# Another source buffer for the fourth bf16 row copy behind the second LayerNorm

## The edit

For groups 0 to 2, the bf16 copy of row tile 3 behind the second LayerNorm is written to `xbf(0)`, and stored from there. The copies of tiles 0 to 2, the copy of the last group, and the order of all instructions stay as they are.

```diff
             def fin_at(g, q):
                 if q < 3:
                     return xbf(4 + q), [xbf_t[4 + q]]
                 if g == NG - 1:
                     return xt[:, 11, 0:512].bitcast(BF16), [xt_t[11]]
-                return pmb[:, 0, :, :].rearrange("p a b -> p (a b)"), pm_t[0]
+                return xbf(0), [xbf_t[0]]
```

## The program it belongs to

```python
u = x @ w_in + b_in                       # conformer | q | k | v
mix = concat(conformer_conv(u_conv), sliding_window_sink_attention(q, k, v)) @ w_out
x = layer_norm(ALPHA * x + mix, g_ln1, b_ln1)
x = layer_norm(ALPHA * x + memory_cross_attention(x, mem, w_q, w_kv, w_o), g_ln2, b_ln2)
x = layer_norm(ALPHA * x + hierarchical_moe(x, ...), g_ln3, b_ln3)   # 16 experts, top 2 of one group

def memory_cross_attention(x, mem, w_q, w_kv, w_o):   # 4 heads of 256, 256 memory tokens
    s = einsum('bshd,bmhd->bhsm', q, k) * 256 ** -0.5
    return einsum('bhsm,bmhd->bshd', softmax(s), v).reshape(B, S, D) @ w_o
```

## The kernel as it stood

| what | value |
|---|---|
| median of 3 runs | 1095.43 us (1088.0 to 1097.87) |
| the profiled execution | 1098.76 us, span 1096.2 us (core 1, the slowest) |
| spans of the 8 cores | 1064.2 to 1096.2 us |
| TensorE busy | 868.4 us, 79% of the span |
| VectorE, ScalarE, GpSimd busy | 42%, 39%, 12% |
| chain that ended last, by engine | PE 68%, DMA 16%, DVE 8%, ACT 3% |
| of this, `DMA x2b<-pmb` | 4% |
| ScalarE's wait for that store, in one piece | 15.2, 15.0, 21.8, 23.1, 20.9, 22.7, 21.5, 21.9 us on cores 0 to 7 |
| `DMA sb<-wbf` (expert weights), longest pieces in the chain of core 1 | 28.13 us at 751.25, 35.73 us at 806.48 |

### Its profile

How to read it: one execution, slowest core, us unless ns; L and a number is a source line. 1 busy time by engine, 2 the same in 40 slices (tenths; PEclk the granted TensorE clock), 3 DMA queues, 4 the chain that set the end, 5 groups by cost and what they waited for, 6 DMA issues and landing times.

```text
span 1096.2 us, 13252 instructions; the slowest of 8 cores (1064.2 to 1096.2 us)
## 1 busy us (share of the span) xinstructions
PE 868.4 (79%) x4558; PEld 416.5 (38%) x4558; DVE 458.6 (42%) x841; ACT 431.7 (39%) x741; POOL 132.5 (12%) x177
## 2 busy tenths in 40 slices
PE   3999999999969899389989951999887999990000
PEld 0545445444424344144344420455343555540000
DVE  4414114131147573245555558233122333334997
ACT  1445445454354753335447340333222333332221
POOL 3011011010122000000000001111111111106600
PEclk9999999999989988678799985999888999996555
DMA  9999989799999999999394894699999945557997
GB/s 133 170 130 112 132 106 127 114 110 144 162 177 200 153 111 150 146 145 197 68 166 141 123 222 154 203 299 293 331 320 279 301 146 139 131 219 246 331 317 294
DMA packets 49264, 203.96 MB, mean 186 GB/s; under 512 B 5616, under 2 KB 6128, under 8 KB 47664
## 3 DMA queue, kind: packets, MB, share of 16 engines
q0 software_dynamic: 26880, 99.20, 58.5%
q1 hardware_dynamic: 22320, 103.92, 28.0%
HBM read 325.10 MB, written 83.36 MB: 373 GB/s over the span
## 4 chain that ended last, share of the span: by engine, by line
PE 68%; DMA 16%; DVE 8%; ACT 3%; issue 3%; POOL 2%; DVEq 0%; POOLq 0%; SPq 0%; ACTq 0%
PE ps L254 45%; PE ps L1332 13%; PE ps L1359 6%; DMA sb<-wbf 6%; DMA ring<-Yd,posi 4%; DMA x2b<-pmb 4%; POOL ring L1431 2%; DMA win<-w_in 2%; PE ps L1321 2%; PE ps L1348 1%; DVE xt L801 1%; DVE qm L888 1%; PE ps L844 1%; PE ps L925 1%; DVE xt L794 1%
## 5 line engine op out<-in xcount | busy, mean ns | idle before, releaser
L1332 PE MATMUL ps<-sb,xgT 128*128 x752 | 186.4, 393 | 19.2 <-DMA sb<-wbf 13.8
L1332 PEld LDWEIGHTS ps<-sb,xgT 128*128 128x128 bf16 x752 | 73.3, 101 | 103.7 <-issue 31.7
L254 PE MATMUL ps<-xb,win 128*128 128x512 bf16 x416 | 95.8, 390 | 18.5 <-DMA win<-w_in 18.5
L254 PE MATMUL ps<-hbuf,diag 128*128 128x512 bf16 x496 | 109.4, 379 | 0.0
L1359 PE MATMUL ps<-sb,hT 128*128 x376 | 88.8, 379 | 1.8 <-DVE hT L1351 1.2
L1292 POOL DMA_INDIRECT xg<-x2b,idx x47 | 45.6, 969 | 308.5 <-PE ps L1321 195.6
L1324 ACT ACTIVATE xgT<-ps 128x1024 bf16<-128x1024 bf16 x47 | 48.1, 1024 | 81.1 <-PE ps L1321 81.1
L817 DVE SCALAR_TENSOR_TENSOR xt<-xt,ps 128x512 f32<-128x512 f32 x64 | 43.7, 685 | 71.5 <-PE ps L254 68.8
L1367 DVE COPY yb<-ps 128x512 f32<-128x512 f32 x47 | 32.5, 691 | 97.3 <-PE ps L1359 61.6
L254 PEld LDWEIGHTS ps<-hbuf,diag 128*128 128x128 bf16 x496 | 48.1, 97 | 59.2
L254 PEld LDWEIGHTS ps<-xb,win 128*128 128x128 bf16 x416 | 40.9, 100 | 70.3 <-issue 25.6
(11 more groups left out here) (210 smaller groups left out, 1274.9 us busy)
## 6 DMA issues: line engine op xcount, KB each, us to landing
sb<-wbf SPq DMA_DIRECT2D x43, 3072.0 KB, 12.7
wbf<-wexp POOLq DMA_DIRECT2D x36, 1024.0 KB, 35.6
Yd<-yb SPq DMA_DIRECT2D x47, 512.0 KB
sb<-wexp POOLq DMA_DIRECT2D x4, 3072.0 KB, 33.4
xt<-xtok SPq DMA_DIRECT2D x16, 512.0 KB, 23.4
x2f<-xt SPq DMA_DIRECT2D x16, 512.0 KB, 11.7
ring<-x2f SPq DMA_DIRECT2D x16, 512.0 KB, 9.3
outp<-ring SPq DMA_DIRECT2D x16, 512.0 KB, 14.1
```

The costliest lines, as they stand in the source:

```text
L254: S.op("pe", lambda h: h.matmul(out_ap, lhsT=lhsT, rhs=rhs, start=start, stop=stop), reads=reads, writes=[outT_], inc=stop)
L1332: S.op("pe", lambda h, k=k, pb=pb, half=half: h.matmul(pb[:, :], lhsT=xgT[:, i, k, :], rhs=wv(b, 8 * half + k), start=k == 0, stop=k == 7) ...
```

## On the chip

New time over old: 0.9893, so faster.

The changed kernel takes 1083.47 us (median of 18 runs), the kernel before 1096.9 us (median of 18, run beside it). The ratio is 0.9893, with a 95% interval of 0.9863 to 0.9923: 11.7 us of 1096.9 by the ratio, 13.4 us by the medians. The ratio leaves out runs in which the cores of one die were held at a lower clock.

What follows compares the result with a forecast made beforehand. The prediction took TensorE to set the pace where the change acts, held up once by a store's landing. It took 14.5 us off every core, plus perhaps 1 us through the clock: 1095.4 - 15 = 1080 us, range 1071 to 1091 us.

Steps and rivals of the forecast that it cites:

- Step 1: Middle stage: ScalarE waits 14.98 us on group 0's fourth store before group 1's first exponentials, holding TensorE up; the change removes this.
- Step 2: Group 0's fourth store still lands at 455.25; group 2's first copy comes forward by at most 14.6 us, 14.5 us per core.
- the term: The 14.5 us taken off every core, from group 2's first copy running 14.6 us after the landing.
- Step 3: Fourth-copy stores of groups 0 to 2: only one costs anything; the other two find their buffer free in time.
- Step 4: Core 1's 14.98 us wait nearly all recovered; on cores that waited 21 to 23 us, some 7 us returns on that landing.
- Step 5: After the middle stage: weight loads, gathers and expert loop move forward with the work, 1095.4 - 15 = 1080 us.
- The prediction's rival: Expert loop's weight-load waits (28.1, 35.7 us pieces) grow by the saving; time stays 1094 us; within 1% had chance 0.23.

## Afterwards

### Why the prediction was right in its time, and where its sum missed

**The main cause.** Before, ScalarE waited 15 to 23 us, with every engine behind it, to write the first exponentials of group 1's softmax into a buffer from which the store of group 0's fourth row copy was still being read. The change takes this wait away, and the kernel is 1.1% faster. It is not 2.1% faster, because the store did not become faster: it reads another buffer now, the first of the four that hold the copies behind the first LayerNorm. The next writer of that buffer, the cast of the first row copy of the next group but one, waits 10.0 to 13.5 us for the same landing, and 5.1 to 9.8 us for the landing of the next group's store. With the same number of bytes stored from a buffer that nobody was waiting for (the fourth tile's rows are left out, and the third's stored twice), the kernel took 0.979 of the time before (1063.75 us against 1086.84 us). With the copy in the last of the four buffers, whose next writer comes some 10 us later, it took 0.9779 (1062.36 us against 1086.84 us). The change took 0.9893.

Below, "the table" is the routing table, which is computed once, between the middle stage and the expert loop; its start tells how long everything up to there took. Means are over cores 2 to 7, since cores 0 and 1 were at a granted clock of 0.81 in the profiled execution of before.

**Step 1, the wait is real and on the path: right.** Taking all of it away brought the table from 665.9 to 641.8 us and the time down by 2.1%.

**Step 2, the landing stays where the queues put it, and the cast into the new buffer can come forward to it, by 14.5 us on every core: right but for a microsecond.** The wait on group 0's store ended at 454.25 us before and 454.31 us after, in the mean, and the cast now runs at that moment. Before, it ran 14.6 us later on core 1 (469.85 against 455.25), from which the term was taken, but 12.8 to 14.5 us later on cores 2 to 7, 13.5 us in the mean.

**Step 3, only one of the three stores costs anything: this is the step that failed.** It was read from the kernel before, and true there. On core 4, group 1's store was issued at 488.42 us instead of 502.69 us, while the staging of expert weights was still in the queues. What comes behind moved forward too: the load of the first two experts' weights went out at 507.19 us instead of 521.46 us, and kept the engines full. The store took 41.1 us to land instead of 18.7 us, thus landed at 529.5 us instead of 521.4 us, and its landing met the new writer of the buffer. The full queues are plainest on core 1. Before, the window from 485 to 545 us (DMA share in 40 slices of 1.5 us) has a hole, in which nothing was left to move:

```profile
DMA  9999979999998999899999998100000000000898
```

After, it has none:

```profile
DMA  9997989999999998998999898999999999999999
```

With the loads of the first two experts' weights held back until the first copy of group 3 was written, the store landed in 29.1 to 32.6 us, the second wait was gone on all eight cores, and the table was ready 14.2 us earlier than before the change. That is close to the 14.5 us that the sum had. The store still took longer than the 7.7 to 20.9 us of before; this is put down to its earlier issue, beside staging that had not run out, and was not tried apart. With the change as it is, the table came only 8.2 us earlier. The sum of the pieces, 13.5 us less a mean second wait of 8.05 us, gives 5.5 us, and 2.7 us is left that no run assigns. The prediction had put 1 us to a better clock behind a shorter gap; whether the 2.7 us is that is not shown.

**Step 4, nearly all is recovered on core 1, and 7 us comes back as a new wait on the other cores: too small.** The new first wait was 12.9 us on core 1 and 11.9 us in the mean on cores 2 to 7. Core 1 also came to it faster: its granted clock from 404 to 438 us was 0.81 before and 0.95 after, so its two waits can't be compared by themselves. On cores 2 to 7 the exponentials now run at 431.7 us and the cast is ready at 442.4 us, in the mean: the new writer stands 10.7 us behind the old one and not 13.5 us. The sum took this distance at its old length, though a part of that length was TensorE running slowly behind the gap: on core 3 the granted clock was 0.50 (1.2 GHz) from 438 to 456 us and 0.73 in the 14 us behind. Work behind a shorter gap takes less, and more waiting is left. This doesn't touch step 2, since the cast runs at the landing either way.

**Step 5, the rest moves forward with it: right.** From its first to its last matmul start, the expert loop takes 298.8 us before, 298.6 us after, and 299.6 us with the whole wait gone. The prediction's rival, that the loop's waits for weight loads take the gain back, is ruled out: TensorE's waits for them are 13.8 us before and 16.1 us after on core 1, and the long pieces of the chain, 28.13 and 35.73 us, became 32.60 and 34.27 us.

**The time, in part luck.** 15 us were forecast and 11.7 to 13.4 us measured, more than the 8.2 us at the table or the 9.1 us in the mean span of cores 2 to 7. In the profiled execution of before, cores 0 and 1 were at a granted clock of 0.81 in the middle stage, core 1 was the slowest, and between the two profiled executions they gained 20.4 and 18.6 us at the table. Such pairs come and go. Of the thirteen runs of the change that the ratio counts, nine have one or two pairs with a mean clock of 0.887 to 0.894, where all other cores have 0.903 or more, and in five of them the slowest core is in such a pair. The four runs of the change without a pair took 1077.4 to 1080.0 us. Five runs of before that are on record without one, taken later beside the experiments, took 1083.4 to 1089.1 us. By their medians the change would be worth about 8 us (an estimate, as these runs were not taken beside each other), which is what the table shows. The forecast of 15 us was thus nearer to the measured time than to what the change does on a core at the usual clock.

**Why the landing is so late.** The kernel before issues 15 transfers of 1 MB that stage expert weights between 324 and 334 us, and the change leaves them alone; they land after 41 to 185 us. Group 0's eight stores are issued within 8 us. On core 1 before, from 414 to 454 us, after the last of them was issued and until just before the fourth copy landed, the queue of the staging (q0) and the queue of the stores (q1) moved, in packets, MB and share of the DMA engines' time:

```profile
q0 software_dynamic: 931, 3.56, 83.5%
q1 hardware_dynamic: 930, 2.48, 17.2%
```

The two queues are served packet for packet, and the dearer packets of the staging take five sixths of the time. The Trainium skill ("DMA: Bandwidth & Descriptors", "Queues, rings and completion order") says that each DMA engine goes round the queues that have work, one packet at a time. The trace agrees: 931 packets against 930 here, and within 1% of one to one on all eight cores from 416 to 449 us, before and after. By these rows a packet of the stores takes 0.12 us of an engine and one of the staging 0.57 us, so that the 930 packets would take some 7 us of the 16 engines by themselves and 40 us in turn with the other queue (an estimate). Group 1's stores before show the same without the staging. On core 0 they were also eight within 8 us, no staging packet was left from 512 to 519 us, and the fourth copy landed in 7.7 us. So it is the other queue and not the number of stores. That less staging in the queue would bring group 0's store down early follows from this, but was not tried.

### What to carry to other kernels

When a buffer is swapped to take away a wait on a store, the store's landing time stays, so look up who writes the new buffer next and how far behind the old waiter it comes: that distance, at the speed the work has without the gap, is the gain. Of several buffers that are free, take the one whose next writer is last; here the fourth of four instead of the first raised the gain from 8.2 to 23.7 us at the table, and from 1.1% to 2.2% in the time, each beside its own runs of before. Stores that cost nothing before must be checked again at their new, earlier time, since a transfer released by the same progress can collide with them. And where the time is that of the slowest of eight cores, read a gain of 1% on the cores as well: here a pair at a lower clock made core 1 over 12 us longer than any core outside the pair.

### What the runs showed of the hardware

A store of 256 KB took 42.98 us beside a full queue of weight staging. Before the change, group 1's took 20.9 us on core 3, where that queue ran out meanwhile, and 7.7 us on core 0, where none of it was left. While both queues had work, they moved 931 and 930 packets in 40 us, in 83.5% and 17.2% of the engines' time.

Two cores of a die can be at a lower clock while the other two are not. In the profiled execution of before, from 492 to 510 us, core 1 (PE, PEld, DVE, ACT and POOL busy, granted clock, DMA share, GB/s):

```profile
492.00:510.00 18.00, 18.00 (x95) 8.65 (x94) 13.85 (x29) 11.11 (x19) 0.00 (x0) 0.81 0.99 135
```

```profile
492.00:510.00 18.00, 18.00 (x85) 8.20 (x84) 12.82 (x26) 12.67 (x22) 0.00 (x0) 1.00 1.01 137
```

TensorE is busy without a break on both, the one at 0.81 and the other at full clock (2.4 GHz). The wait on group 0's store hid part of this on core 1: the core came to it later and waited 14.98 us instead of 23.08 us.
